# Attention weights as a difference formed by two matmuls instead of a VectorE subtraction

**Trace summary.** One profiled execution on the slowest core, in us unless ns is written; L12 is line 12 of the kernel. 1 busy time (PEld: TensorE's weight loads), 2 busy tenths in 40 slices (PEclk: granted clock), 3 DMA queues, 4 the chain that ended last, 5 costly groups with the idle time before them and its releaser, 6 DMA issues.

```text
span 3700.1 us, 40645 instructions; the slowest of 8 cores (3654.6 to 3700.1 us)
## 1 busy us (share of the span) xinstructions
PE 2397.5 (65%) x12056; PEld 1090.0 (29%) x12200; DVE 2240.8 (61%) x3122; ACT 1596.2 (43%) x2745; POOL 436.1 (12%) x416
## 2 busy tenths in 40 slices
PE   2454656566765687878654565565767648888885
PEld 0122223233333233333221232322333323333332
DVE  1675756688785446455365667765878735546362
ACT  1336365355453435243124553625545534434242
POOL 0000000000000224133100000000000014224140
PEclk9675765755556799999976767575555579999776
DMA  5330321300101958375431323031010078458272
GB/s 137 53 46 12 46 35 23 58 1 1 23 1 19 130 68 103 50 99 73 69 48 23 46 32 49 1 55 26 1 24 1 1 104 113 61 65 103 35 91 97
DMA packets 254727, 186.85 MB, mean 50 GB/s; under 512 B 4272, under 2 KB 243888, under 8 KB 254512
## 3 DMA queue, kind: packets, MB, share of 16 engines
q0 software_dynamic: 246976, 162.54, 32.6%
q1 hardware_dynamic: 7536, 21.69, 1.8%
HBM read 338.36 MB, written 8.39 MB: 94 GB/s over the span
## 4 chain that ended last, share of the span: by engine, by line
PE 45%; issue 18%; ACT 16%; DVE 12%; DMA 6%; POOL 1%; SPq 1%; DVEq 0%; ACTq 0%; POOLq 0%
PE psZ L924 7%; PE psT L848 6%; PE psZ L816 5%; ACT AT L855 5%; PE psT L964 5%; DMA wbB<-w_up 3%; DVE A L839 2%; PE psW L964 2%; PE psW L924 2%; PE psW L590 2%; PE psM L862 2%; PE psW L901 2%; PE psM L964 2%; PE psM L924 2%; ACT G L824 2%
## 5 line engine op out<-in xcount | busy, mean ns | idle before, releaser
L836 DVE TENSOR_TENSOR_SCAN G<-G 128x128 f32<-128x128 f32 (+15 forms) x256 | 618.0, 2421 | 183.9 <-ACT G L824 183.0
L924 PE MATMUL psZ<-hT,wbB 128*128 128x512 bf16 x1378 | 413.8, 400 | 161.2 <-ACT halo L951 80.9
L848 PE MATMUL psT<-cbf_sb,A 128*128 128x128 bf16 x2176 | 395.3, 292 | 167.2 <-ACT AT L855 103.9
L824 ACT ACTIVATE G<-psZ 128x512 f32<-128x512 f32 (+3 forms) x640 | 339.8, 533 | 252.4 <-DVE A L839 77.2
L862 PE MATMUL psM<-v_sb,AT 128*128 128x64 bf16 x2176 | 311.6, 245 | 145.0 <-ACT AT L855 121.9
L816 PE MATMUL psZ<-kT,qT 64*128 64x512 bf16 (+3 forms) x640 | 327.8, 521 | 109.9 <-ACT G L824 96.4
L855 ACT ACTIVATE AT<-psT 128x128 bf16<-128x128 bf16 (+15 forms) x256 | 275.3, 1075 | 233.5 <-PE psM L862 170.5
L839 DVE TENSOR_TENSOR A<-G 128x128 bf16<-128x128 f32 (+15 forms) x256 | 323.1, 1282 | 64.2 <-PE psM L862 42.3
L848 PEld LDWEIGHTS psT<-cbf_sb,A 128*128 128x128 bf16 x2176 | 241.5, 131 | 322.6 <-issue 317.6
L675 DVE SCALAR_TENSOR_TENSOR acc<-hc,pvec_sb,acc 128x512 f32<-128x512 f32 x480 | 320.5, 739 | 0.0
L924 PE MATMUL psW<-hT,wbB 128*128 128x512 bf16 x694 | 271.3, 391 | 7.0 <-ACT halo L951 5.6
(11 more groups left out here) (173 smaller groups left out, 3557.5 us busy)
## 6 DMA issues: line engine op xcount, KB each, us to landing
wbB<-w_up POOLq DMA_DIRECT2D x176, 512.0 KB, 8.1
wbA<-w_in POOLq DMA_DIRECT2D x40, 1024.0 KB, 10.1
wbA<-w_out POOLq DMA_DIRECT2D x16, 1024.0 KB, 9.3
wd<-w_down POOLq DMA_DIRECT2D x4, 2816.0 KB, 25.3
x_sb<-x SPq DMA_DIRECT2D x4, 2048.0 KB, 34.4
out<-x_sb SPq DMA_DIRECT2D x4, 2048.0 KB, 6.9
gbc<-rows SPq DMA_DIRECT2D x4, 512.0 KB, 5.8
goutbc<-rows SPq DMA_DIRECT2D x2, 384.0 KB, 17.6
```

The costliest lines, as they stand in the source:

```text
L824: T.op("act", lambda e, n=n, g=g, c0=c0, w=w, zb=zb: e.activation(out=G[g][:, 2048 - n + c0:2048 - n + c0 + w], in_=psZ[:, zb * 512:zb * 5 ...
L836: T.op("dve", lambda e, rev=rev: e.tensor_tensor_scan(out=rev, data0=rev, data1=rev, initial=1.0, op0=ALU.mult, op1=ALU.bypass), reads=[(" ...
L848: T.op("pe", lambda e, c=c, g=g: e.transpose(psT[:, c * 128:(c + 1) * 128], A[g][:, c * 128:(c + 1) * 128], identb), reads=[("A", g), "cbf ...
L924: T.op("pe", lambda e, k=k, b=b, s=s, which=which, pi=pi: e.matmul(bank(b), lhsT=wbB[s][:, k, which, pi * 128:(pi + 1) * 128], rhs=hT[:, k ...
```

**Starting point.**

| | us |
|---|---|
| time, median of 2 runs | 3739.26 (3681.66 to 3796.86) |
| the profiled execution's own time | 3701.64 |
| its span (slowest core, 6) | 3700.1 |
| spans of the 8 cores | 3654.6 to 3700.1, granted clock 0.730 to 0.744 |
| PE busy | 2397.5 (65%) |
| DVE busy | 2240.8 (61%) |
| ACT busy | 1596.2 (43%) |
| POOL busy | 436.1 (12%) |

**Computes.**

```python
for i in range(s // Q_BLOCK):            # Q_BLOCK = 128
    n = (i + 1) * Q_BLOCK
    z = einsum("bhqd,bhkd->bhqk", qb, kb[:n]) * scale
    log_1m_beta = where(mask, -softplus(z), 0.0)
    log_beta = -softplus(-z)
    log_a = log_beta + cumsum(log_1m_beta, reverse=True) - log_1m_beta
    a = where(mask, exp(log_a), 0.0)
    o = einsum("bhqk,bhkd->bhqd", a, vb)
```

**Change tried.** The scan writes its running product as bf16 into a buffer Rb of its own (it takes the place of A, with a column of ones at its end), and no subtraction follows. Each 128x128 tile of weights is made, transposed, by two matmuls that add up in PSUM: the tile shifted by one column times the identity, and the tile times the negated identity. The result is f32, so psT holds 1024 columns instead of 2048: units with more than 8 tiles fill and copy it in two rounds.

```diff
@@ -436,7 +436,8 @@
     off[0] = e2
     GW = 2052
     G = [alloc("G%d" % i, [128, GW], F32)[0] for i in range(2)]
-    A = [alloc("A%d" % i, [128, S], BF16)[0] for i in range(2)]
+    RBW = 2064
+    A = [alloc("Rb%d" % i, [128, RBW], BF16)[0] for i in range(2)]
     AT, _ = alloc("AT", [128, S], BF16)
     mixer_end = off[0]
     off[0] = B
@@ -449,6 +450,7 @@
 
     identb = cbf[:, 0:128]
     maskL = cbf[:, 128:256]
+    negident = cbf[:, 256:384]
     ones32 = cf32[:, 0:128]
     tril = cf32[:, 128:256]
 
@@ -615,7 +617,7 @@
             T.op("act", lambda e, h=h: e.activation(out=wsT[:, h, :], in_=psT[:, 0:128], func=AF.Copy),
                  reads=[("psT", 0)], writes=["wsT"])
         for b in range(2):
-            T.op("dve", lambda e, b=b: e.memset(G[b][:, 2048:2049], 1.0), writes=[("G", b)])
+            T.op("dve", lambda e, b=b: e.memset(A[b][:, 2048:2049], 1.0), writes=[("A", b)])
 
     def emit_win(l, J):
         evq = {"i": 0}
@@ -832,28 +834,38 @@
             j, h = units[ui]
             n = 128 * (4 * J + j + 1)
             g = ui % 2
-            rev = bass.AP(G[g], 2047, [[GW, 128], [-1, n]])
-            T.op("dve", lambda e, rev=rev: e.tensor_tensor_scan(out=rev, data0=rev, data1=rev, initial=1.0,
-                                                                op0=ALU.mult, op1=ALU.bypass),
-                 reads=[("G", g)], writes=[("G", g)])
-            T.op("dve", lambda e, n=n, g=g: e.tensor_tensor(out=A[g][:, 0:n], in0=G[g][:, 2049 - n:2049],
-                                                            in1=G[g][:, 2048 - n:2048], op=ALU.subtract),
-                 reads=[("G", g)], writes=[("A", g)])
+            revg = bass.AP(G[g], 2047, [[GW, 128], [-1, n]])
+            revr = bass.AP(A[g], 2047, [[RBW, 128], [-1, n]])
+            T.op("dve", lambda e, revg=revg, revr=revr: e.tensor_tensor_scan(out=revr, data0=revg, data1=revg, initial=1.0,
+                                                                            op0=ALU.mult, op1=ALU.bypass),
+                 reads=[("G", g), ("A", g)], writes=[("A", g)])
 
         def st_tr(ui):
             j, h = units[ui]
             i = 4 * J + j
+            n = 128 * (i + 1)
+            off = 2048 - n
             g = ui % 2
-            for c in range(i + 1):
-                T.op("pe", lambda e, c=c, g=g: e.transpose(psT[:, c * 128:(c + 1) * 128], A[g][:, c * 128:(c + 1) * 128],
-                                                           identb),
-                     reads=[("A", g), "cbf"], writes=[("psT", 1)] if c >= 8 else [("psT", 0)])
+            nh = (i + 1 + 7) // 8
+            for hf in range(nh):
+                c_lo, c_hi = 8 * hf, min(8 * hf + 8, i + 1)
+                for c in range(c_lo, c_hi):
+                    cc = c - c_lo
+                    pk = ("psT", 0 if cc < 4 else 1)
+                    T.op("pe", lambda e, c=c, cc=cc, g=g, off=off: e.matmul(
+                        psTf[:, cc * 128:(cc + 1) * 128], lhsT=A[g][:, off + c * 128 + 1:off + c * 128 + 129],
+                        rhs=identb, start=True, stop=False), reads=[("A", g), "cbf"], writes=[pk])
+                    T.op("pe", lambda e, c=c, cc=cc, g=g, off=off: e.matmul(
+                        psTf[:, cc * 128:(cc + 1) * 128], lhsT=A[g][:, off + c * 128:off + c * 128 + 128],
+                        rhs=negident, start=False, stop=True), reads=[("A", g), "cbf"], writes=[pk])
+                ncol = (c_hi - c_lo) * 128
+                rk_ = [("psT", 0)] + ([("psT", 1)] if ncol > 512 else [])
+                T.op("act", lambda e, c_lo=c_lo, ncol=ncol: e.activation(out=AT[:, c_lo * 128:c_lo * 128 + ncol],
+                                                                         in_=psTf[:, 0:ncol], func=AF.Copy),
+                     reads=rk_, writes=["AT"])
 
         def st_cp(ui):
-            j, h = units[ui]
-            n = 128 * (4 * J + j + 1)
-            T.op("act", lambda e, n=n: e.activation(out=AT[:, 0:n], in_=psT[:, 0:n], func=AF.Copy),
-                 reads=[("psT", 0), ("psT", 1)] if n > 1024 else [("psT", 0)], writes=["AT"])
+            pass
 
         def st_av(ui):
             j, h = units[ui]
@@ -1111,7 +1123,7 @@
     ident = np.eye(128, dtype=np.float32)
     kk, mm = np.meshgrid(np.arange(128), np.arange(128), indexing="ij")
     maskL = np.where(kk >= mm, NEG, 0.0).astype(np.float32)
-    cbf = np.concatenate([ident, maskL], axis=1).astype(ml_dtypes.bfloat16)
+    cbf = np.concatenate([ident, maskL, -ident], axis=1).astype(ml_dtypes.bfloat16)
     tril = (mm <= kk).astype(np.float32)
     cf32 = np.concatenate([np.ones((128, 128), np.float32), tril], axis=1)
     shared = {
```

More of the change, by code:

```diff
@@ L375, in build @@
     gfin_d = nc.dram_tensor("g_final", [D], F32, kind="ExternalInput").ap()
-    cb_d = nc.dram_tensor("cbf", [128, 256], BF16, kind="ExternalInput").ap()
+    cb_d = nc.dram_tensor("cbf", [128, 384], BF16, kind="ExternalInput").ap()
     cf_d = nc.dram_tensor("cf32", [128, 256], F32, kind="ExternalInput").ap()
@@ L393, in build @@
     x_sb, _ = alloc("x_sb", [128, NT, D], F32)
-    cbf, _ = alloc("cbf_sb", [128, 256], BF16)
+    cbf, _ = alloc("cbf_sb", [128, 384], BF16)
     cf32, _ = alloc("cf32_sb", [128, 256], F32)
```

**Forecast.** VectorE was taken to bound the attention at 7.5 us a unit of 1920 keys; the psT chain would replace it at 6.5 us, saving about 140 us, plus 10 us for the clock: from about 3700 to 3550 us, range 3410 to 3680.

**After the run.** Slower: a run takes 4.9% more time than it did.

| | before | after |
|---|---|---|
| time, median | 3684.54 us (10 runs, 3679.47 to 3796.86) | 3895.23 us (12 runs, 3847.92 to 3973.95) |
| ratio, after to before | | 1.0486, 95% interval 1.0436 to 1.0536: slower |
| profiled execution, slowest core | 3700.1 us | 3895.4 us |
| VectorE busy | 2240.8 us (61%) | 1937.8 us (50%) |
| TensorE busy | 2397.5 us (65%) | 2696.4 us (69%) |

The ratio leaves out executions in which the cores of one die (four of the eight) were clearly held back by a lower clock, which is why it is not the quotient of the medians; two of the kernel after that were held back less, 3893.12 and 3897.34 us, are still in it, and without them the others (3847.92 to 3869.06 us) give about 1.045.

The account below looks back on a forecast made before the run.

Parts of the forecast that it names:

- What bounded the kernel, and what left it: Late attention: VectorE sets the pace, 7.5 us a unit of 1920 keys; removing 256 subtractions takes 323 us off it.
- The added TensorE work: Transposing weight tiles in the attention: 2176 more matmuls at 0.10 to 0.11 us each, about 230 us of TensorE.
- The chain of a unit: Attention unit of 1920 keys: fill, copy, fill, copy, product and handovers take 6.4 us and replace VectorE as the limit.
- the score matmuls: In an attention unit of 1920 keys: 1.7 us of TensorE, put mostly in the gaps of the chain through psT.
- the strongest way to the other side: Attention: fixed order puts score matmuls and sigmoids first, TensorE becomes a serial 8 us chain; 3780 us, slower by over 2% 0.13.
- the 10 us named for it: TensorE with fewer gaps may be granted its higher clock for part of the time; 10 us gain added.
- The f32 rounds: Attention units over 1024 keys fill and copy psT in two rounds, with one more fixed cost on ScalarE.

**Why the prediction was wrong.**

**Main cause.** In a unit of the attention (one head, one block of 128 queries) TensorE fills psT with transposed tiles, ScalarE copies psT to AT, and TensorE multiplies AT with V; over 1024 keys the f32 result makes this two fills and two copies in turn. The kernel became 4.9% slower because the second matmul of each tile went onto a chain in which TensorE, at its lower clock, and ScalarE's copies take turns. With the second matmul alone left out, the kernel took 3614.84 us (ratio to before 0.9801, 0.9773 to 0.9829) against a ratio of 1.0486 with it: 252 us for 2176 matmuls, 0.116 us each (241 us and 0.111 each if the two longest executions that the ratio counts, 3893 and 3897 us, are left out, which makes it 1.045). Two in a row are 0.11 us apart at this clock, so they were paid in full. That they were paid at all lies in the turns: with psT filled and copied by bank, one beside the other, a unit of 1792 keys took 6.69 us at the same clock instead of 8.41, with every matmul kept. The whole balance in ratios, times 3685 us: no subtraction -136, f32 in two rounds +63, second matmul +252, sum +179.

**What bounded the kernel, and what left it: right in part.** The prediction had VectorE as the pace of the attention, and the subtraction's 323 us did go. Alone (the product transposed in bf16, no subtraction, no second matmul) that gave 136 us; the prediction expected about 140 us, but as the net of the whole change. VectorE was not the limit by itself. The chain that ended last, 1000 to 1100 us of the kernel before:

```profile
by line: issue 27.0%; PE psT L848 22.0%; PE psZ L816 20.0%; ACT AT L855 15.5%; DVE A L839 12.6%; PE psM L862 4.0%; ACT G L824 1.5%; PE psZ L821 1.5%; DVEq L1054 0.2%; DVE G L836 0.2%; ACTq L1054 0.2%
```

Its longest "issue" pieces stand where the timeline has the scans (3.95 us from 1054.32, a scan of 4.16 us from 1054.19), so VectorE makes up about 40% of it and TensorE 48%. Half of this chain already ran over the engine that was to get the new work.

**The added TensorE work: right in size.** The prediction named 230 us for the added matmuls; they cost 241 to 252 us.

**The chain of a unit: here it failed.** The prediction said that fill, copy, fill, copy and product make 6.4 us for 1920 keys, "with the score matmuls (1.7 us) put mostly in the gaps", and so expected 6.5 us a unit. Such units took 8.5 us. The term that failed most is the score matmuls, put at almost nothing (6.4 became 6.5). In a turn of 8.41 us of a smaller unit, 1792 keys, each copy hides one score matmul (0.58 and 0.60 us); the others, 0.54 + 0.32 + 0.54 us with a mask matmul of 0.11 us, 1.5 us in all, stand inside the fills, on the chain. The members that the prediction did list come to 6.9 us (fills 3.6, products 1.0, copies 1.85, handovers 0.5), where its own prices give about 6.0 for 1792 keys. The products run one by one between the next unit's fill matmuls, and the next copy waits for both. In 100 us of the late attention TensorE waited 22 us for copies (15.1 before fills, 6.6 before products), and VectorE waited 52.1 us for the fill matmuls. The change shortened VectorE's work in a unit from 6.3 to 4.2 us and lengthened the chain over TensorE and ScalarE. What the prediction gave as the strongest way to the other side, a fixed order with scores ahead, a serial chain of 8 us a unit and 3780 us (slower by over 2%: 13%), is in kind what happened; the chain was still longer than that, and the kernel another 70 to 115 us slower.

**The order is a part of it, not all.** With the same instructions in another fixed order, made by assuming dearer matmuls, the kernel took 3773.46 us (ratio 1.0221), with AT tracked in two halves, so that products of the first half need not wait for the second copy, 3770.23 us (1.0224). Each wins back about 97 us of the 179 and no more (about 85 of 167 with the ratio 1.045). So it was not the amount of matmuls alone, and not the order alone.

**The clock: the 10 us named for it did not come.** The prediction took off 10 us for a TensorE with fewer gaps at its higher clock (2.4 GHz). In the late attention (1000 to 1100 us) the granted clock was 0.53, against 0.50 before (1.2 GHz is 0.50), though TensorE was busy 77 instead of 70 us of 100. With psT filled bank by bank, the copy of one beside the fill of the other, it was 1.00 through the same stretch, and the kernel took 3587.55 us with all the matmuls of the change (fastest of four executions; the kernel before, 3688). The two parts of that gain can be told apart in units of 1792 keys: 8.41 us after the change, 6.69 us with the rounds by bank at the same clock of 0.50, 4.93 us with them at 1.00; the kernel before took 6.96 us at 0.50. By these rows, without the higher clock this kernel would hardly be faster than the one before. In the kernel with AT in halves, units of 2048 keys came every 7.55 us at 0.50, every 5.26 us after the rise.

The Trainium skill, "TensorE: Matmul & The Clock Gate", section "Wait — 56ns, not 53.3ns?", gives 106.7 ns between matmuls of 128 columns at the lower clock and 55.6 ns at the higher. The traces agree: two fill matmuls take 0.40 us and one 0.29 in the kernel after, 0.28 and 0.22 where the clock was 1.00, so 0.11 and 0.06 us apart.

**The f32 rounds: right in kind, small.** Filling and copying psT in two rounds of f32 cost 63 us here, between the kernel with the product transposed in bf16 in one round, at a ratio of 0.9631 (0.9543 to 0.9718), and the one with one f32 matmul per tile, at 0.9801 (0.9773 to 0.9829); the intervals lie only 0.0055 apart, so the size is loose (20 to 105 us). The Trainium skill, "PSUM — Partial Sum Buffer", section "Specifications (TRN2)", has matmuls write fp32 on this chip and transposes the input's type; by that page, a difference made by adding matmuls cannot keep the bf16 space. No run here tried it.

**Left open.** What raised the clock is not shown. With rounds by bank and no wait of TensorE for a copy above 0.8 us, it was 1.00 in the late first mixer and 0.50 from 2700 to 2760 us, where TensorE was 94% busy. The kernel before was not seen at the higher clock in its late attention, so what it would gain there is not known. How far the edits of the dependencies act by the waits, and how far by the other fixed order that they bring, was not separated. The clock of 0.78 in the second MLP of the profiled execution (31 us) was not looked into.

**What to carry to other kernels.**

Moving work from the busiest engine to another is priced by the chain that the other engine stands in, not by its idle share: TensorE was 70% busy in the late attention, and yet 2176 new matmuls of about 0.107 us, 233 us in all, cost 241 to 252 us. Ask for the handovers around the buffer that the new work goes through (here one psT and one AT, filled and copied in turn), and count everything that the fixed order may put between them. If the change makes that buffer tighter, split it first, by bank and by reader: that turned a 4.9% loss into a time 2.7% below the kernel before (in its fastest execution), with the same matmuls. And look at the granted clock before putting such a gain down to the split: at the same clock the split only brought the unit back to where it had been (6.69 us against 6.96 before and 8.41 after, 1792 keys), and the rest came with the clock.

**What the runs showed of the hardware.**

- The busy share of TensorE and its waits do not tell the granted clock: with one matmul per tile, 81% busy and waits for copies of up to 1.3 us, it stayed at 0.50 over 100 us. With psT filled bank by bank, and no wait of TensorE for a copy above 0.8 us, it held 1.00 from 1000 to 1100 us (84% busy) and stayed at 0.50 from 2700 to 2760 us (94% busy), in one and the same execution.
- What a level is worth in this pipeline: 6.69 us a unit of 1792 keys at 0.50, 4.93 us at 1.00, with the scan's 3.89 us in both.
- A scan with a bf16 output in another buffer takes what the f32 one in place did: 2425 against 2421 ns in the mean, 4.42 us for 2048 elements in both. It is no faster for the narrower output.
- ScalarE's copy from PSUM costs the same per element from f32 as from bf16: the two copies of the kernel after took 1.02 us for 1024 and 0.81 us for 768 columns from f32; one of 1920 columns from bf16 took 1.76 us in the kernel before. Each further column costs 0.8 ns in both. 1792 columns in two copies take 1.83 us against 1.66 us in one in the kernel before; the 0.17 us are the second copy's fixed part.
- Weights loaded from a tile shifted by one bf16 element load no slower: 128 ns in the mean for the shifted tile, 137 ns for the unshifted.
